# Another order of the experts, and whole token rows, in a mixture-of-experts block

### What is the reference?

```python
logits = h @ router_w + router_b            # 512 tokens, 32 experts
top_v, top_i = lax.top_k(logits, 4)
probs = softmax(top_v)
...
# for each expert e, the tokens that chose it, in blocks of 128
gu = xb @ w_gate_up[e] + b_gate_up[e]       # 1024 x 2048, float32
y  = clamped_swiglu(gu) @ w_down[e] + b_down[e]   # 1024 x 1024
# times the token's weight, added to the token's row of the output
```

### What was edited?

Three things are changed together.

1. The order: by rank from the most tokens (0) to the fewest (31), the places are now 0, then in turn one of the fewest (31, 30, ... 21), one middling (20, 19, ... 11) and one of the most (1, 2, ... 10).
2. Tokens are gathered and added as whole rows of 4 KB, one for each token, for every size. TensorE transposes them in 8 pieces of up to 128 features for every size; before, the folded form had 4 pieces for a block of 64 and 2 for one of 32. VectorE puts the transposed tokens into the folded form that the matmuls use, as its copy with the gains did before.
3. As the plan of an item now needs its tokens in whole and its weights in folded form, VectorE compares 1, 2 or 3 tables of slots for the sizes 128, 64 and 96 (before 1, 1, 2), TensorE sums up 3 (before 2), and ScalarE unfolds the results while it copies them: 2 copies for size 64 and 6 for size 96, where there was one for each block.

```diff
+            link(nc.gpsimd.memset(wanted[:, 0:1], 0.0))
+            for first, n, rank, step in ((1, 11, E - 1, -1), (2, 10, 20, -1), (3, 10, 1, 1)):
+                link(nc.gpsimd.iota(wanted[:, first:first + 3 * n - 2:3], pattern=[[step, n]], base=rank, ...
...
-            link(nc.vector.tensor_scalar(col_back, col_rank, -2.0, float(2 * E - 1), ALU.mult, ALU.add))
-            link(nc.vector.scalar_tensor_tensor(col_place, col_rank, 2.0, col_back, ALU.mult, ALU.min))
-            nc.vector.tensor_scalar(at_place, iota_e[0:E, :], col_place, None, ALU.is_equal)...
+            nc.vector.tensor_scalar(at_place, wanted[0:E, :], col_rank, None, ALU.is_equal)...
...
 gather
-                    for n_, (b, off) in enumerate(blocks):
-                        nc.gpsimd.indirect_dma_start(
-                            out=xg[:, off:off + D * b // P], out_offset=None, in_=folded(h2_rows, b),
-                            in_offset=bass.IndirectOffsetOnAxis(ap=plan_i[:, n_:n_ + 1], axis=0)) \
+                    nc.gpsimd.indirect_dma_start(
+                        out=xg[0:size, :], out_offset=None, in_=h2_rows[:, :],
+                        in_offset=bass.IndirectOffsetOnAxis(ap=plan_i[0:size, 0:1], axis=0)).then_inc(gathered, 32)
...
 scatter
+                    nc.gpsimd.indirect_dma_start(
+                        out=out_rows[:, :], out_offset=bass.IndirectOffsetOnAxis(ap=plan_i[0:size, 6:7], axis=0),
+                        in_=yrow[0:size, :], in_offset=None, compute_op=ALU.add).then_inc(scattered, 32)
...
 results (ScalarE)
-                        last = nc.scalar.activation(yrow[:, off:off + w], YD[:, off:off + w], ACT.Copy,
-                                                    scale=plan_w[:, 6 + n_:7 + n_])
+                        w, row = D * b // P, 64 * n_
+                        for j in range(P // b):
+                            own = slice(j * b, (j + 1) * b)
+                            last = nc.scalar.activation(yrow[row:row + b, j * w:(j + 1) * w], YD[own, off:off + w],
+                                                        ACT.Copy, scale=plan_w[own, 6 + n_:7 + n_])
...
 plan (VectorE)
-                for n_, (b, _) in enumerate(blocks):
+                for n_, of_block in enumerate((whole, of_64, of_32)[:{64: 2, 96: 3, 128: 1}[size]]):
...
 turned_in (VectorE)
+                        x_ = xt[:, off:off + w].rearrange("p (c j n) -> p c j n", j=J, n=b)
+                        y_ = YD.rearrange("p (j c n) -> p c j n", j=J, n=P)[:, :, :, 64 * n_:64 * n_ + b]
...
 plan (TensorE)
-                for n_ in range(2):
+                for n_ in range(3):
...
 turn_in (TensorE)
-                    for b, off in SIZES[size]:
-                        for c in range(KD * b // P):
-                            at = slice(off + c * P, off + (c + 1) * P)
-                            last = nc.tensor.transpose(YD[:, at], xg[:, at], ident[:])
+                    settle(pe)
+                    for k in range(KD):
+                        last = nc.tensor.transpose(YD[:, k * P:k * P + size], xg[0:size, k * P:(k + 1) * P],
+                                                   ident[0:size, 0:size])
```

More of the change, by code:

```diff
@@ L171, in block_kernel @@
         above = rt[0:E, 1280 + 2 * E:1280 + 3 * E]
-        col_key, col_rank, col_back, col_place, col_first = (
-            rt[0:E, 1280 + 3 * E + n:1281 + 3 * E + n] for n in range(5))
+        col_key, col_rank, col_first = (rt[0:E, 1280 + 3 * E + n:1281 + 3 * E + n] for n in range(3))
         by_expert, by_place = rt[0:E, 1384:1387], rt[0:E, 1387:1390]
@@ L177, in block_kernel @@
         at_item = rt[0:E, 1416:1416 + 4 * LISTED].rearrange("p (b j) -> p b j", b=4)
+        wanted = region(8, 832, E)
         xg = region(9, 0, 1024)
@@ L190, in block_kernel @@
         slots_32 = region(8, 640, P)
-        more_64 = region(8, 1536, P)
-        more_32 = region(8, 1664, P)
-        onehot = region(8, 1024, 512).bitcast(BF16).rearrange("p (b t n) -> p b t n", b=2, t=T)
+        more_64 = region(8, 1792, P)
+        more_32 = region(8, 1920, P)
+        onehot = region(8, 1024, 768).bitcast(BF16).rearrange("p (b t n) -> p b t n", b=3, t=T)
         wTe = region(6, 1024, 512)
@@ L220, in block_kernel @@
         tile_0 = sb("tile_0", [P, T])
-        copy_no = sb("copy_no", [P, 2])
         plan_i = sb("plan_i", [P, 8], I32)
@@ L247, in block_kernel @@
         YD = SBK[:, :, :].rearrange("p b n -> p (b n)")
-        found_at = TT[:, 1008:1008 + 2 * VALS]
+        found_at = TT[:, 1008:1008 + 3 * VALS]
         arrived = [sem(f"arrived{j}") for j in range(SLOTS)]
@@ L327, in turned_at @@
             return (512 * n_, 512 * n_ + 256) if size == 64 else (0, 512)
-        def folded(rows_, b):
-            return rows_.rearrange("s (j n) -> (s j) n", j=P // b)
         def each_item(eng, body):
@@ L488, in _ @@
             link(nc.gpsimd.memset(region(8, 1024, 1024), 0.0))
-            for j in range(4):
-                link(nc.gpsimd.memset(copy_no[32 * j:32 * j + 32, 0:1], float(j // 2)))
-                link(nc.gpsimd.memset(copy_no[32 * j:32 * j + 32, 1:2], float(j)))
             link(nc.gpsimd.iota(iota_e, pattern=[[1, E]], base=0, channel_multiplier=0,
                                 allow_small_or_imprecise_dtypes=True))
+            link(nc.gpsimd.memset(wanted[:, 0:1], 0.0))
+            for first, n, rank, step in ((1, 11, E - 1, -1), (2, 10, 20, -1), (3, 10, 1, 1)):
+                link(nc.gpsimd.iota(wanted[:, first:first + 3 * n - 2:3], pattern=[[step, n]], base=rank,
+                                    channel_multiplier=0, allow_small_or_imprecise_dtypes=True))
             pool.dma_start(rb_all, router_b[0:1, :].to_broadcast([P, E])).then_inc(late_in, 16)
@@ L506, in go @@
                 def go(size):
-                    blocks = SIZES[size]
-                    for n_, (b, off) in enumerate(blocks):
-                        nc.gpsimd.indirect_dma_start(
-                            out=xg[:, off:off + D * b // P], out_offset=None, in_=folded(h2_rows, b),
-                            in_offset=bass.IndirectOffsetOnAxis(ap=plan_i[:, n_:n_ + 1], axis=0)) \
-                            .then_inc(gathered, 32 // len(blocks))
+                    nc.gpsimd.indirect_dma_start(
+                        out=xg[0:size, :], out_offset=None, in_=h2_rows[:, :],
+                        in_offset=bass.IndirectOffsetOnAxis(ap=plan_i[0:size, 0:1], axis=0)).then_inc(gathered, 32)
                 pool.wait_ge(plan_ready, item + 1)
@@ L751, in go @@
                     for n_, (b, off) in enumerate(SIZES[size]):
-                        w = D * b // P
-                        last = nc.scalar.activation(yrow[:, off:off + w], YD[:, off:off + w], ACT.Copy,
-                                                    scale=plan_w[:, 6 + n_:7 + n_])
+                        w, row = D * b // P, 64 * n_
[3 more added lines that the diff above has]
+                                                        ACT.Copy, scale=plan_w[own, 6 + n_:7 + n_])
                     last.then_inc(y_ready, 1)
@@ L964, in _ @@
             be = [P, T, E]
-            dve.wait_ge(pool_made, 19)
+            dve.wait_ge(pool_made, 15)
             link(nc.vector.tensor_copy(ones_b[:], ones[:]))
@@ L1031, in _, with plan @@
             dve.wait_ge(counts_there, 1)
-            def plan(e, size, item, base, at, slots=None):
-                blocks = SIZES[size]
-                for n_, (b, _) in enumerate(blocks):
-                    of_block = slots[b] if slots is not None else {128: slots_128[:, 0:P], 64: slots_64, 32: slots_32}[b]
+            def plan(e, size, item, base, at, whole, of_64, of_32):
+                for n_, of_block in enumerate((whole, of_64, of_32)[:{64: 2, 96: 3, 128: 1}[size]]):
                     for t in range(T):
@@ L1043, in plan @@
                 found = found_at.rearrange("p (b c) -> p b c", c=VALS)
-                nc.vector.tensor_reduce(plan_w[:, 0:2], found[:, :, 2:5], AX_X, ALU.add)
-                nc.vector.tensor_reduce(tok_f[:], found[:, :, 0:2], AX_X, ALU.add).then_inc(dve_chain, 1)
-                dve.wait_ge(dve_chain, base + at + 1)
[L1047 to L1054, removed]
+                if size == P:
+                    nc.vector.tensor_reduce(plan_w[:, 0:1], found[:, 0:1, 2:5], AX_X, ALU.add)
+                else:
+                    nc.vector.tensor_reduce(plan_w[:, 0:2], found[:, 1:3, 2:5], AX_X, ALU.add)
+                nc.vector.tensor_reduce(tok_f[:, 0:1], found[:, 0:1, 0:2], AX_X, ALU.add).then_inc(dve_chain, 1)
+                dve.wait_ge(dve_chain, base + at + 1)
+                nc.vector.tensor_copy(plan_i[:, 0:1], tok_f[:, 0:1]).then_inc(plan_ready, 1)
             PLAN_0 = made[0]
-            by_rows(dve, load(dve, C_AT, S), lambda size: plan(0, size, 0, PLAN_0, 0))
+            by_rows(dve, load(dve, C_AT, S), lambda size: plan(0, size, 0, PLAN_0, 0, slots_128[:, 0:P], slots_64,
```

(12 more changed lines are left out.)

### What does the profiler show before the change?

How to read it: one execution, slowest core, us unless ns; L and a number is a source line. 1 busy time by engine, 2 the same in 40 slices (tenths; PEclk the granted TensorE clock), 3 DMA queues, 4 the chain that set the end, 5 groups by cost and what they waited for, 6 DMA issues and landing times.

```text
span 1515.5 us, 26332 instructions
## 1 busy us (share of the span) xinstructions
PE 1379.8 (91%) x8012; PEld 689.1 (45%) x8013; DVE 505.4 (33%) x1482; ACT 243.5 (16%) x408; POOL 129.0 (9%) x141
## 2 busy tenths in 40 slices
PE   6999999999489999999999899899989989887786
PEld 6997666679323433444443333333333333322222
DVE  5734443433523222222243232322322332223222
ACT  5422555221201000000010000100000000000000
POOL 1000001000011001000010101101011110100001
PEclk9999999999689999999999999999999999988888
DMA  9340032225467669999999999999999999999995
GB/s 308 100 129 29 14 98 87 81 87 222 181 245 291 257 253 399 379 393 351 413 353 415 411 414 403 409 417 409 415 411 411 407 410 415 410 410 413 416 415 187
DMA packets 94048, 464.91 MB, mean 307 GB/s; under 512 B 8488, under 2 KB 32968, under 8 KB 44856
## 3 DMA queue, kind: packets, MB, share of 16 engines
q1 hardware_dynamic: 81440, 434.14, 71.2%
q0 software_dynamic: 11696, 29.65, 7.4%
q10 hardware_dynamic: 872, 0.57, 0.1%
HBM read 449.23 MB, written 15.09 MB: 306 GB/s over the span
## 4 chain that ended last, share of the span: by engine, by line
DMA 42%; PE 26%; issue 2%; DVE 1%; SPq 1%; DVEq 0%; POOL 0%; ACT 0%; POOLq 0%; ACTq 0%
DMA ring<-in_w_gate_up_dram 22%; DMA ring<-in_w_down_dram 20%; PE PJ L1496 16%; PE SBK L1496 8%; PE TT L1549 1%; PE TT L1629 1%; DVE work L1141 0%; SPq L406 0%; SPq L353 0%; DVEq L353 0%; DVE work L1130 0%; SPq L403 0%; DVE work L1170 0%; DVE work L1172 0%; PE TT L1469 0%
## 5 line engine op out<-in xcount | busy, mean ns | idle before, releaser
L1496 PE MATMUL PJ<-ring,work 128*64 128x512 f32 (+2 forms) x3264 | 629.2, 538 | 73.1 <-DMA ring<-in_w_gate_up_dram 54.0
L1496 PEld LDWEIGHTS PJ<-ring,work 128*64 128x64 f32 (+2 forms) x3264 | 207.0, 134 | 423.7 <-issue 338.2
L1496 PE MATMUL SBK<-ring,work 128*64 128x512 f32 (+2 forms) x1632 | 297.3, 522 | 1.4 <-DVE work L1179 1.4
L1496 PEld LDWEIGHTS SBK<-ring,work 128*64 128x64 f32 (+2 forms) x1632 | 105.8, 132 | 188.9 <-issue 174.1
L1141 DVE COPY work<-PJ 128x256 f32<-128x256 f32 (+1 forms) x66 | 29.5, 489 | 288.3 <-PE PJ L1496 288.3
L524 POOL DMA_INDIRECT out_dram<-work,plan_i x42 | 66.2, 1577 | 616.5 <-issue 349.2
L735 ACT ACTIVATE work<-PJ 128x256 f32<-128x256 f32 (+1 forms) x66 | 25.4, 436 | 434.5 <-PE PJ L1496 434.5
L753 ACT ACTIVATE work<-SBK,plan_w 128x512 f32<-128x512 f32 (+2 forms) x42 | 27.7, 681 | 354.0 <-PE SBK L1496 354.0
L509 POOL DMA_INDIRECT work<-h_rows,plan_i x44 | 44.2, 1005 | 381.6 <-issue 208.6
L1284 PE MATMUL PJ<-w_hi,hT_hi 128*128 128x256 f32 x256 | 73.4, 287 | 0.0
L1284 PE MATMUL PJ<-w_lo,hT_hi 128*128 128x256 f32 x256 | 73.1, 286 | 0.0
(11 more groups left out here) (239 smaller groups left out, 1259.7 us busy)
## 6 DMA issues: line engine op xcount, KB each, us to landing
ring<-in_w_gate_up_dram SPq DMA_DIRECT2D x256, 1024.0 KB, 7.7
ring<-in_w_down_dram SPq DMA_DIRECT2D x128, 1024.0 KB, 7.4
raw<-in_w_in_dram SPq DMA_DIRECT2D x18, 1024.0 KB, 8.5
raw<-in_w_out_dram SPq DMA_DIRECT2D x4, 1024.0 KB, 6.6
work<-in_x_dram SPq DMA_DIRECT2D x4, 512.0 KB, 5.2
raw<-in_w_branch_b_dram SPq DMA_DIRECT2D x2, 1024.0 KB, 5.7
work<-rel_rows POOLq DMA_DIRECT2D x8, 256.0 KB, 4.1
raw<-in_w_branch_a_dram SPq DMA_DIRECT2D x2, 1024.0 KB, 5.5
```

Source lines behind the costliest of these rows:

```text
L1496: ins = mm(dst[j * b:(j + 1) * b, off + col:off + col + n], lhs[:, off + c * P + j_in * b:off + c * P + (j_in + 1) * b], w[:, j * W + col: ...
```

### How fast was the old version?

| | |
|---|---|
| time, median of 3 runs | 1517.74 us (1517.22 to 1518.24) |
| the profiled execution | 1517.29 us, span 1515.5 us |
| TensorE matmul (PE) busy | 1379.8 us, 91% |
| VectorE busy | 505.4 us, 33% |
| ScalarE busy | 243.5 us, 16% |
| GpSimd busy | 129.0 us, 9% |
| moved by DMA | 464.91 MB, mean 307 GB/s |
| of it queue q0 (the indirect DMAs among others) | 29.65 MB in 11696 packets, 7.4% of the engines' time |
| mean granted TensorE clock | 0.962 of full speed |

### Did it help?

Run time went up by 3.0%.

| kernel | median | ratio to the kernel before, 95% interval |
|---|---|---|
| before | 1517.48 us (4 runs) | |
| after | 1562.91 us (1560.29 to 1566.11, 4 runs) | 1.0302 (1.0281 to 1.0324) |

A forecast was written before the change was run, and what follows sets the result against it. TensorE was taken to bound the kernel up to about 790 us, the weight stream afterwards. 1517.7 - 18 (pairs) - 10 (second block) - 6 (rows) + 2 (matmuls) + 4 (tail) = 1490 us, range 1477 to 1507.

The forecast's parts named there:

- The failed step: New order's turn of large, small and middling items: TensorE about 94 us, stream 95 us; ring holds the 15 us swing.
- The forecast's balance of turns: In the new order, TensorE's about 94 us per turn matches 95 us of stream, which runs without gaps nearly to the end.
- The gain at the three large/small pairs (18 us): Old order's pairs between 596 and 790 us take 70.1 us, stream needs 63.4; new order takes back 18 us.
- the 20 us of idle stream that the forecast counted: Stream idle over the old order's three large/small pairs, between 596 and 790 us: 20 us.
- The gain at the fullest expert's second block (10 us): Block loads nothing while ring is full, about 24 us idle; about 10 us regained as it meets an emptier ring.
- The rows (6 us of gain): Whole 4 KB rows instead of 2 KB and 1 KB pieces help the stream: 0.2 us per item, 6 us in all.
- The costs (2 us of matmuls, 4 us of tail): Added transposes and plan matmuls cost perhaps 2 us in tight turns; tail with items over 64 tokens costs 4 us.
- The strongest way to slower: TensorE, idle in light items, drops its clock; large turns exceed 95 us, kernel ends near 1526 us; slower: 0.05.

### Why was the prediction wrong?

**Outcome.** A gain of 28 us was forecast, to 1490 us; the measured time is 1562.9 us against 1517.5 us, 45.4 us longer. Two causes were isolated. Alone, the new order costs 27.6 us (1543.9 against 1516.3 us, ratio 1.0170) and the whole token rows cost 31.9 us (1548.2 us, ratio 1.0203). Together they cost 45.4 and not 59.5 us. A likely reason, which no run tests, is that a slower stream of weights costs little while it waits for TensorE.

**The main cause: weights loaded in another sequence than they are used.** The failed step was that a turn of a large and two light items (an item is a block of up to 128 tokens of one expert), 94 us of TensorE against 95 us of stream, swings by 15 us and that the ring of 12 slots, which holds a whole expert, absorbs it. The two sums were nearly right (with the loads put right a turn has 92.8 us of TensorE's work, and the stream, never idle, takes 97.0 us), but the turn took 106.4 us in the kernel after. The ring never gave a full expert of lead. The loads were issued 0 to 11 for each expert, while TensorE takes the next item's first gate/up chunks before this item's down chunks. So four loads that were not yet due, about 10 us of stream at 31.7 us for twelve, went ahead of those that were due. During a large item they waited for down slots that it frees last (the stream fell to 257 GB/s for 14 us), with everything behind them. After the two light items TensorE then stood idle for 9.35 us. With the new order alone and only the sequence of the loads put in the order of use, the load queue's waits for down slots fell from 121.4 to 2.9 us, the turn from 105.5 to 97.0 us and the kernel from 1543.9 to 1501.2 us, ratio 0.9895 to the kernel before. The forecast's balance of turns holds, but only with those loads.

**The old order does not suffer so, though it needs the lead as well.** With the loads in the order of use it gained only 4 us (1512.8 us). It puts one light item between two large ones, a pair that TensorE bounds at 70.1 us, so that the stream has time to catch up. With each load made to wait for the slot two further on, though, the old order lost 70 us and the new one 54.

**Where the 28 us of the order lie.** Starts on TensorE in the profiled executions, in us:

| | before | new order alone | new order, loads in the order of use | experts done more than before |
|---|---|---|---|---|
| large item of the fullest expert | 505.56 | 541.09 | 533.36 | 1 |
| next large item | 600.49 | 671.25 | 652.83 | 2 |
| first item of 96 | 805.49 | 981.04 | 939.40 | 5 |
| end | 1515.5 | 1543.2 | 1502.4 | 0 |

With 31.7 us of stream for each expert done more, the new order alone loses 3.8 us up to the first large item, 3.5 us in the turn with the fullest expert's second block, 9.7 us in the three turns with an item of 128 that follow, and 10.7 us from the first item of 96 to the end. With the loads in the order of use the first three losses become gains of 3.9, 7.2 and 13.5 us; the last stays a loss, of 11.5 us.

**The gain at the three large/small pairs (18 us).** It did not come. Two full turns with an item of 128 took 105.5 and 105.4 us with the new order alone, against 70.1 us for a pair and 31.7 us for a light item at the stream's pace, 101.8 us: 4 us lost in each. There was also less to gain than the 20 us of idle stream that the forecast counted: over a pair of the kernel before the stream moves 383 GB/s, over a turn in which it is never idle 412 GB/s, which makes, as an estimate, about 5 of the 70 us idle.

**The gain at the fullest expert's second block (10 us).** It did not come either. From the fullest expert's large item to the next one are 94.9 us in the kernel before, with two experts, and 132.9 us in the kernel after, with three (546.75 to 679.63): 38 us more, where the stream needs 31.7. With the new order alone and the loads in the order of use they are 119.5 us, so that here too the forecast gain of an emptier ring comes only with those loads.

**The rows (6 us of gain).** The sign was wrong. I had read a longer group of loads once per item as the cost of small pieces, which larger pieces would lessen. In the trace of before this is the add to the output, and it costs the same with whole rows (360 against 364 GB/s). The gather, which had cost only its bytes when spread over 128 partitions, now lands on 64 and takes the stream down to 301 GB/s for 4 us, 1.2 us per item. With all gathers at 128 rows on 128 partitions, and so more bytes, the rows alone went from 1548.2 to 1535.1 us. The Trainium skill states in SBUF — State Buffer, under Door 1: The DMA port swizzle, that DMA bandwidth depends on how many of the 16 ports the partitions reach, and its table puts partitions 0 to 63 on one half of the ports. The traces agree with that for the gather (301 against 424 GB/s); for the add, which reads 64 partitions, they show no such loss (360 against 364). They don't show the ports themselves.

Of the 18 us that the rows still cost with such gathers, the first large item starts 9 us later (its forty matmuls at 514.58 us, before at 505.56), partly by waits put down to "issue"; 4 us of the delay are there already at the second plan's matmuls (450.02 against 446.05 us). From the last add's issue to the end are 12.5 us, in place of 10.1. The rest lies in the stream, where gathers of 128 rows move more bytes: queue q0 has 36.59 MB in place of 29.65. Why the start is later was not tested.

**The costs (2 us of matmuls, 4 us of tail).** In the large/small pairs the added transposes and plan matmuls were hidden, as forecast: with the rows alone changed a pair takes 70.3 us, before 70.1, and TensorE has 13 us more of matmuls in the whole kernel after. The tail was sized too small. At the end two turns hold two items of 96 each (blocks of 64 and 32 tokens), and TensorE bounds them at 100 to 101 us, against 98.8 us for a turn with one such item in the kernel after. With the new order alone and the loads in the order of use the last such turn still has 102 us, where the stream needs 95 to 97, so it is a limit of this order itself.

**The strongest way to slower** named TensorE's lower clock after idle time. The clock does fall (the granted clock is 0.69 over the 9 us of a wait, and 0.50, the lower of its two levels, at its end), and eight matmuls take 5.78 in place of 3.60 us, but that is 2 us in a turn that is 11 us too long. The idle time itself was the loss, and its cause was the sequence of the loads. The kernel after with both repairs, the loads in the order of use and gathers onto 128 partitions, was not run.

### What carries over to other kernels?

A ring of buffers gives only the lead that its sequence of loads allows. So issue loads in exactly the sequence of use, including what is used early to hide another engine's work, before judging an order of work by its sums. A balance of "so much compute against so much transfer" per turn holds only if the slots that come free last don't hold up loads that are due sooner. And a gather beside a saturated stream should spread over all 128 partitions, even in smaller pieces or with more bytes; for the adds to the output the number of partitions made no difference here.

### What did the runs show of the hardware that was not expected?

- A gather of 64 rows of 4 KB onto 64 partitions took a saturated stream from 426 to 301 GB/s for 4 us. A gather of 128 rows of 4 KB onto 128 partitions left it at 424. The adds to the output took it to 360 GB/s from 64 partitions and to 364 from 128.
- A loop body of TensorE that holds each item twice made it wait for its own program: 200 packets and 3.28 MB on the queue that loads programs, where there were 28 and 0.46 MB, and idle times of 6 us put down to "issue"; the kernel took 1643.6 us, where 1543.9 us was the time of the order alone. The Trainium skill says in Runtime: NRT & Kernel Launch, under Instruction fetch mechanics, that a taken branch to a page outside the small window of loaded instructions has to wait for its fetch. That is in line with these numbers; which branch waited, the trace does not say.
